# One program without a barrier ahead of the mixers of a bidirectional encoder layer

## The diff under test

The semaphores of the first part are cleared by POOL while the program runs and used again by the mixers, and the barrier is gone. The steps of `mix` are split: keys, state products (one for both directions, taken into a state for each with a weight of 0 or 1), the bias loads and the first attention steps are issued among the value tiles, and `h` is stored by token block, so that its memory comes free as tiles are done. The values' tiles run in the order 4, 5, 6, 7, 3, 2, 1, 0. `w_out` is loaded in four pieces of rows, the chunks' weights lie in four buffers (`SLOT`), and the down weights are issued after the later gate and up weights.

```diff
+    def recycle(self):
+        self.spent = list(self.semaphores)
+        numbers = [s.num for s in self.spent]
+        assert numbers == list(range(numbers[0], numbers[-1] + 1))
+        return range(numbers[0], numbers[-1] + 1)
...
-    h_hi, h_lo = mem.at("h_hi", 39, [P, KD, T], F32R), mem.at("h_lo", 71, [P, KD, T], F32R)
+    h = [mem.at(f"h{half}", at, [P, 4, 2, KD, P], F32R) for half, at in enumerate((71, 39))]
...
+        pool.sem_clear(spent).then_inc(recycled, 1)
...
+    def take_state(dve, j):
+        dve.wait_ge(local_done, j + 1)
+        if j:
+            dve.wait_ge(state_added, TAKEN * j)
+        for d in range(DIRS):
+            side = sh.sides[:, d, KEY_ORDER[j]:KEY_ORDER[j] + 1]
+            for half in range(2):
+                part = state[:, d, 2 * half:2 * half + 2]
+                found = banks[6 + half][:, 0:2 * (MLD + 1)].rearrange("p (h e) -> p h e", h=2)
+                if j == 0:
+                    dve.tensor_scalar(part, found, side, None, ALU.mult).then_inc(state_added, 1)
+                else:
+                    dve.scalar_tensor_tensor(out=part, in0=found, scalar=side, in1=part, op0=ALU.mult, op1=ALU.add)\
+                       .then_inc(state_added, 1)
...
+    def vector_third(dve):
+        for pair in range(2, PAIRS):
+            dve.wait_ge(k_turned, pair + 1)
+            dve.tensor_scalar(na_k_t[:, pair, 0:BANK], banks[pair][:], sh.gain_k[:], None, ALU.mult).then_inc(k_vector, 1)
+        take_state(dve, 4)
         dve.wait_ge(masked, 2)
+        dve.wait_ge(sh.m_loaded, 16 * DIRS * MLH)
         for d in range(DIRS):
             dve.tensor_tensor(weight[:, d], m_all[:, d], mask[:, d].unsqueeze(1).to_broadcast([P, MLH, P]), ALU.add)\
                .then_inc(arg_ready, 1)
+        maxima(dve, 0)
+        dve.wait_ge(q_read, 1)
         for d in range(DIRS):
             dve.wait_ge(carry_ready, d + 1)
-            dve.tensor_tensor(q_scaled[:, d], sh.q_t[:], carry[:, d], ALU.mult).then_inc(scaled_ready, 1)
+            dve.tensor_tensor(carry[:, d], q_t[:], carry[:, d], ALU.mult).then_inc(scaled_ready, 1)
+        take_state(dve, 5)
+        maxima(dve, 1)
+        normalise(dve, 0)
+        take_state(dve, 6)
...
+    def local_state(pe, j):
+        c = KEY_ORDER[j]
+        pe.wait_ge(keys_ready, j + 1)
+        sh.wait_read(pe, sh.first_v + V_ORDER.index(c))
+        if j == 0:
+            pe.wait_ge(units.cols_ready, 4)
+            pe.wait_ge(units.ones_ready, 3)
+        else:
+            pe.wait_ge(state_added, TAKEN * j)
+        for h in range(MLH):
+            last = pe.matmul(local(h), keys[:, c - 1, h], sh.v[:, c, h], start=True, stop=True)
+        last.then_inc(local_done, 1)
...
+    def tensor_within(pe, i):
+        if i == 3:
+            local_state(pe, 1)
+        if i == 4:
+            local_state(pe, 3)
+        if i == 5:
+            turn_keys(pe, 0)
+            turn_keys(pe, 1)
+        if i == 6:
+            scores(pe, 0)
+        if i == 7:
+            local_state(pe, 6)
+    def tensor_beside(pe, i):
+        if i == 0:
+            own_queries_and_keys(pe)
+        if i == 1:
+            other_keys(pe, 0)
+            other_keys(pe, 1)
+        if i == 2:
+            local_state(pe, 0)
+            other_keys(pe, 2)
+            other_keys(pe, 3)
+        if i == 3:
+            local_state(pe, 2)
+            other_keys(pe, 4)
+            other_keys(pe, 5)
+        if i == 4:
+            other_keys(pe, 6)
+            turn_rest(pe)
+        if i == 5:
+            turn_keys(pe, 2)
+            turn_keys(pe, 3)
+            local_state(pe, 4)
+        if i == 6:
+            local_state(pe, 5)
+            own_scores(pe)
+            scores(pe, 1)
...
-        def states(d):
+        def sums(d):
+            pe.wait_ge(scaled_ready, d + 1)
+            pe.wait_ge(weighted_ready, d + 1)
+            if d == 0:
+                pe.wait_ge(state_added, TAKEN * (NC - 1))
+            sh.wait_read(pe, sh.first_v + NC - 1)
             for h in range(MLH):
-                for c in range(1, NC):
-                    last = pe.matmul(sum_bank(d, h), sh.k_weighted[d][:, c - 1, h], sh.v[:, c, h], start=(c == 1), stop=(c == NC - 1))
-                if h % 2:
-                    last.then_inc(states_done, 1)
...
+        sp.wait_ge(sh.recycled, 1)
+        prefetch.load_down(sp, 0)
+        sp.wait_ge(sh.u_ready, MLH)
         sp.dma_start(gn[:].rearrange("p h e -> p (h e)"), gn_dram.rearrange("o h e -> (o h e)").partition_broadcast(P))\
           .then_inc(gn_loaded, 16)
         prefetch.ffn_gain(sp)
-        prefetch.mix_weights(sp)
+        width = 2 * GRID_W - 1
+        sp.wait_ge(sh.tile_done, sh.first_v + 3)
+        for h in range(NAH):
+            sp.dma_start(bias[heads[h % 2], h // 2],
+                         bass.AP(tensor=rpb_dram.tensor, offset=h * ROWS * SLOTS * width,
+                                 ap=[[1, GRID_W], [width, ROWS * SLOTS], [1, GRID_W]])).then_inc(bias_loaded[h // 2], 16)
+        sp.wait_ge(keys_done, NC - 1)
+        prefetch.load(sp, 0)
+        for rows in reversed(range(4)):
+            sp.wait_ge(sh.tile_done, sh.first_v + V_ORDER.index(rows) + 1)
+            prefetch.mix_weights(sp, rows)
         sp.wait_ge(sums_done, DIRS)
-        sp.wait_ge(bias_ready, PAIRS)
-        prefetch.weights(sp)
+        for c in range(1, 3):
+            prefetch.load(sp, c)
...
-        states(0)
-        scores(0)
+        scores(pe, 2)
         sums(0)
-        scores(1)
-        states(1)
+        sums(1)
         turn(0)
-        sums(1)
-        scores(2)
+        scores(pe, 3)
         turn(1)
         for n in range(STEPS):
-            if n and n + AHEAD < STEPS:
-                scores(n + AHEAD)
-            if n and n + 1 < STEPS:
-                turn(n + 1)
-            values(n)
-            if n == 0:
-                scores(AHEAD)
-            if n == 4:
+            if n < STEPS - 1:
+                values(n)
+            if n + AHEAD < STEPS:
+                scores(pe, n + AHEAD)
+            if n + 2 < STEPS:
+                turn(n + 2)
...
+        load_weights(sp, 3)
+        sp.wait_ge(mixed, HALVES)
+        weights.load_down(sp, 1)
+        weights.load(sp, 4)
+        weights.load_down(sp, 2)
+        for c in range(5, COUNT):
+            load_weights(sp, c)
+            load_down(sp, c - 2)
+        load_down(sp, COUNT - 2)
+        load_down(sp, COUNT - 1)
...
-    second = second_half(nc, mem, sh, units, first, down, x, norm_mix, w_in, b_gates, conv_w, conv_b, gq, gk, w_q, w_k,
-                         halo, order, ident, banks)
-    run(nc, first, second)
-    mem.clear_semaphores()
+    second = second_half(nc, mem, sh, units, first, down, spent, x, norm_mix, w_in, b_gates, conv_w, conv_b,
+                         gq, gk, w_q, w_k, halo, order, ident, banks)
+    mem.recycled = mem.spent
     weights = Prefetch(mem, w_out, w2_gate, w2_up, w2_down, norm_ffn2)
-    mixers = mix(nc, mem, sh, units, rpb, gn, ident, banks, weights)
+    mixers = sh.mixers = mix(nc, mem, sh, units, rpb, gn, ident, banks, weights)
     last = finish(nc, mem, sh.x, mixers, weights, norm_final, out, out_stored, ident, banks)
-    run(nc, mixers, last)
+    run(nc, (first, second, mixers, last))
```

More of the change, by code:

```diff
@@ L98, in __init__, with run @@
         self.sync, self.gpsimd, self.scalar, self.vector, self.tensor = sync, gpsimd, scalar, vector, tensor
-def run(nc, first, second):
+def run(nc, phases):
     with nc.Block() as block:
@@ L105, in _ @@
         def _(sp):
-            first.sync(sp)
-            second.sync(sp)
+            for phase in phases:
+                phase.sync(sp)
         @block.gpsimd
         def _(pool):
-            first.gpsimd(pool)
-            second.gpsimd(pool)
+            for phase in phases:
+                phase.gpsimd(pool)
         @block.scalar
         def _(act):
-            first.scalar(act)
-            second.scalar(act)
+            for phase in phases:
+                phase.scalar(act)
         @block.vector
         def _(dve):
-            first.vector(dve)
-            second.vector(dve)
+            for phase in phases:
+                phase.vector(dve)
         @block.tensor
         def _(pe):
-            first.tensor(pe)
-            second.tensor(pe)
+            for phase in phases:
+                phase.tensor(pe)
 A11, A12, A21, A22 = (0, 0), (0, 1), (1, 0), (1, 1)
@@ L996, in second_half @@
     tiles = [8, 2, WINB, WINB, 1, 1, TT]
-    outputs = [(s, t) for s, count in enumerate(tiles) for t in range(count)]
+    outputs = [(s, V_ORDER[i] if s == V_ML else i) for s, count in enumerate(tiles) for i in range(count)]
     first_output = [sum(tiles[:s]) for s in range(len(tiles))]
-    bank_of = [t % 4 if s == C_IN else t % 2 if s in (GATES, V_ML) else (n - first_output[V_NA] + 2) % 6
+    bank_of = [t % 4 if s == C_IN else (n - first_output[s]) % 2 if s in (GATES, V_ML) else (n - first_output[V_NA] + 2) % 6
```

(177 more changed lines are left out.)

472 lines of the change are left out of this document (204 added, 268 removed).

## The program it belongs to

```python
def reference(x, ...):
    for l in range(DEPTH):                       # DEPTH = 1, x is 1 x 1024 x 1024, float32
        x = x + 0.5 * swiglu(rmsnorm(x, norm_ffn1[l]), w1_gate[l], w1_up[l], w1_down[l])
        h = rmsnorm(x, norm_mix[l])
        proj = h @ w_in[l]
        c_ml, v_ml, o_ml, g_ml, q_na, k_na, v_na = jnp.split(proj, SPLITS, axis=-1)
        y_ml = mlstm_mixer(c_ml, v_ml, o_ml, g_ml + b_gates[l], conv_w[l], conv_b[l],
                           w_q_ml[l], w_k_ml[l], gn_ml[l])
        y_na = na_mixer(q_na, k_na, v_na, gq_na[l], gk_na[l], rpb[l])
        x = x + jnp.concatenate([y_ml, y_na], axis=-1) @ w_out[l]
        x = x + 0.5 * swiglu(rmsnorm(x, norm_ffn2[l]), w2_gate[l], w2_up[l], w2_down[l])
        x = rmsnorm(x, norm_final[l])
    return x
```

## The kernel as it stood

| | us |
|---|---|
| median of 3 runs | 1034.14 (1033.73 to 1035.9) |
| profiled execution, its own time | 1036.8 |
| its span on the slowest core (core 2) | 1035.0 |
| PE busy | 986.1 (95%) |
| DVE busy | 688.4 (67%) |
| ACT busy | 447.6 (43%) |
| POOL busy | 382.7 (37%) |

### Profiler output for the unedited kernel

One profiled execution on the slowest core, in us unless ns is written; L12 is line 12 of the kernel. 1 busy time (PEld: TensorE's weight loads), 2 busy tenths in 40 slices (PEclk: granted clock), 3 DMA queues, 4 the chain that ended last, 5 costly groups with the idle time before them and its releaser, 6 DMA issues. The chain is left out here.

```text
span 1035.0 us, 12104 instructions; the slowest of 8 cores (1025.8 to 1035.0 us)
## 1 busy us (share of the span) xinstructions
PE 986.1 (95%) x4517; PEld 805.1 (78%) x4517; DVE 688.4 (67%) x870; ACT 447.6 (43%) x682; POOL 382.7 (37%) x203
## 2 busy tenths in 40 slices
PE   5989999999999999999999999999999998899886
PEld 4868888888888888877888888887877877667665
DVE  5897866766766767666777767742897426568443
ACT  7743334244243243243334433732428333586463
POOL 0246636736735645315454034000100015026543
PEclk9999999999999999999999999999999999999998
DMA  8204233332322412399963335003236009998970
GB/s 248 78 0 153 106 107 94 115 99 92 125 89 92 151 63 92 112 309 305 315 162 92 97 90 149 0 1 103 85 82 177 8 13 209 309 290 263 306 247 20
DMA packets 100652, 141.03 MB, mean 136 GB/s; under 512 B 20497, under 2 KB 68818, under 8 KB 99186
## 3 DMA queue, kind: packets, MB, share of 16 engines
q1 hardware_dynamic: 91378, 122.79, 39.2%
q10 hardware_dynamic: 9024, 17.30, 5.6%
q0 software_dynamic: 192, 0.16, 0.1%
HBM read 119.43 MB, written 20.81 MB: 135 GB/s over the span
## 5 line engine op out<-in xcount | busy, mean ns | idle before, releaser
L89 PE MATMUL bank<-b_hi,a_w_hi 128*128 128x512 f32 x560 | 218.5, 390 | 5.4 <-ACT gate_acc L409 3.9
L90 PE MATMUL bank<-b_lo,a_w_hi 128*128 128x512 f32 x560 | 218.6, 390 | 0.0
L91 PE MATMUL bank<-b_hi,a_w_lo 128*128 128x512 f32 x560 | 218.5, 390 | 0.0
L89 PEld LDWEIGHTS bank<-b_hi,a_w_hi 128*128 128x128 f32 x560 | 105.6, 189 | 28.0 <-issue 6.2
L91 PEld LDWEIGHTS bank<-b_hi,a_w_lo 128*128 128x128 f32 x560 | 105.6, 188 | 22.1
L90 PEld LDWEIGHTS bank<-b_lo,a_w_hi 128*128 128x128 f32 x560 | 105.4, 188 | 21.8
L89 PE MATMUL bank<-down_hi,act_hi 128*128 128x512 f32 x308 | 120.2, 390 | 2.1 <-DVE down_lo L825 1.8
L91 PE MATMUL bank<-down_hi,act_lo 128*128 128x512 f32 x308 | 119.9, 389 | 0.0
L90 PE MATMUL bank<-down_lo,act_hi 128*128 128x512 f32 x308 | 119.9, 389 | 0.0
L800 POOL TENSOR_TENSOR down_sum<-down,down 128x1024 f32<-128x1024 f32 (+1 forms) x30 | 73.6, 2456 | 107.9 <-DVE down_lo L825 96.1
L346 POOL TENSOR_TENSOR a_w_sum<-raw_up 128x512 f32<-128x512 f32 x50 | 69.3, 1391 | 113.6 <-PE bank L91 71.8
(11 more groups left out here) (298 smaller groups left out, 1913.6 us busy)
## 6 DMA issues: line engine op xcount, KB each, us to landing
raw_act<-act_scratch ACTq DMA_DIRECT2D x30, 512.0 KB, 4.6
act_scratch<-act_sums SPq DMA_DIRECT2D x11, 1280.0 KB, 4.7
proj_raw<-w_in SPq DMA_DIRECT2D x48, 256.0 KB, 5.7
raw_up<-w_up SPq DMA_DIRECT2D x11, 1024.0 KB, 7.1
f_raw<-w_gate SPq DMA_DIRECT2D x11, 1024.0 KB, 13.4
f_raw<-w_up SPq DMA_DIRECT2D x11, 1024.0 KB, 16.4
f_down<-w_down SPq DMA_DIRECT2D x11, 1024.0 KB, 13.2
raw_gate<-w_gate SPq DMA_DIRECT2D x10, 1024.0 KB, 5.8
```

The lines of the kernel that those rows point to most:

```text
L89: pe.matmul(out, w_hi, r_hi, start=first, stop=False)
L90: pe.matmul(out, w_hi, r_lo, start=False, stop=False)
L91: return pe.matmul(out, w_lo, r_hi, start=False, stop=last)
```

## Forecast, written ahead of the run

The prediction took TensorE's work and waits, 114 us, to bound the part behind the output product, more than the DMA's 92 us. Output product near 889 us plus 114 us gave 1003 us, range 992 to 1016.

## On the chip

The kernel now needs 1.2% more time.

The kernel became slower: 1047.19 us in the median, against 1035.46 us for the kernel before. The ratio of the two is 1.0118, with a 95% interval of 1.0101 to 1.0134. The medians also hold executions in which one die ran slower, whatever the kernel; the ratios leave them out. The forecast was 1003 us.

The account below looks back on a forecast made before the run.

Parts of the forecast that it names:

- the output product done 23 us earlier: End of the output product: near 889 us instead of about 912 us, after work removed or moved and a longer values' stage.
- 114 us behind it: Behind the output product: TensorE's remaining work of about 106 us plus most of 10.4 us of waits, more than the DMA needs.
- the step that failed: Attention steps behind the barrier: work removed or moved was counted; no term was given for a change of pace.
- The move of work out of the mixers: Chain after the barrier: the barrier gap goes, one set of state matmuls goes, and the rest moves under the values' tiles.
- 4 us for the barrier: At the barrier: the change takes away a gap of about 4 us.
- 12 us for the state products: Chain after the barrier: one of two sets of 56 state matmuls goes, the other moves under the values' tiles; 12 us.
- the other 12 us: Chain after the barrier: the bias, first two attention steps and addition of the window to the bias move out; 12 us.
- The price in the values' stage: Values' stage: it gets about 5 us longer, set against the savings.
- The strongest way to the slower side: Values' tiles: small DVE steps beside POOL's bias additions hold TensorE up and DMA idles; slower by over 0.2% had chance 0.04.
- The figure of 1042 us: Whole kernel: about 1042 us if small DVE steps among the values' tiles hold TensorE up and the DMA idles.
- loads of 27 MB end 92 us later: Behind the output product: about 27 MB remain to load, at 296 GB/s 92 us, ending near 981 us.
- a short tail: After the last loads: gate and up weights come first and only a down block last, so the tail is shorter; no size.

## Afterwards

### Why the prediction was wrong

The prediction said 1003 us, with the output product done 23 us earlier, near 889 us, and 114 us behind it. The kernel was 1.18% slower than before (1047.19 us). On the median core the output product was done 9.1 us later (923.6 us against 914.5 us) and the second feed-forward layer took 119.4 us against 115.7 us.

**The main cause, and the step that failed: the attention steps were taken to run at their old pace, or faster, once two of them had moved.** The sum put a change of their pace at nothing, and gave no reason. They ran slower. A turn is the transposition of one step's probabilities, and the second one opens the attention work behind the mLSTM sums. From the second turn to the end of the output product the kernel after took 56.0 us, the kernel before 38.2 us, as medians of the cores. In the new order VectorE finds the maxima of step n+4 before it copies the turned tile of step n+1, and ScalarE takes the exponentials of step n+4 before its own copy. Those maxima need scores that TensorE has only just issued, and TensorE's next turn, that of step n+2, waits for the copy. In the kernel before, the turn behind the scores was that of step n+1 and needed only the copy of step n, which stood ahead of the maxima. So now scores, maxima, copy, turn and values follow one another in a ring. Step by step VectorE waited 2.4 to 5.1 us for scores, and TensorE 0.6 to 2.8 us for the copy, on the slowest core. With only the two copies moved ahead of maxima and exponentials, the stretch fell to 39.9 us and the time went from 1.0118 to 0.9979 of the time before: 1.4%, more than the whole loss. The prediction counted instructions that left the stretch and didn't follow what each remaining one waits for in the new order, though the diff turns `turn(n + 1)` into `turn(n + 2)`.

**The granted clock made the ring longer.** TensorE stood idle between short bursts, and the granted clock over the stretch was 0.76 in the median, where it was 1.00 before. Ten value matmuls took 2.34 us at the lower of the two levels (1.2 GHz) and 1.28 us at the upper (2.4 GHz). The Trainium skill, in "TensorE: Matmul & The Clock Gate", under "Part 1: The HAM clock gate", says that the gate sets the rate by how busy the engine has recently been; the rows agree, with the clock at 0.72 in the twenty microseconds in which TensorE waited most. With matmuls added into the waits the clock stayed at 0.97 to 1.00 and the stretch fell to 50.8 us, so the clock was worth at least 5 us. It isn't the first cause: one core with the copies moved took 43.7 us at a clock of 0.83, one core of the kernel after 51.6 us at 0.89. With the copies moved the clock rose to 0.91 in the median.

**The move of work out of the mixers was right in sign and too large in size.** The prediction gave 28 us to the barrier, the state products, the bias and the first steps together. From the last read of the values to the second turn, 26.3 us became 9.4 us: 16.9 us, 11.1 us less than forecast. No run moved the pieces one at a time, so the share of each isn't shown. By difference, if 4 us for the barrier and 12 us for the state products are kept, the other 12 us, for the bias and the first two steps, hold about 1 us; a single slow operation of VectorE (2.73 us) was no measure for them.

**The price in the values' stage was put at about 5 us and was 9.6 us.** The stage runs from the first to the last read of a value tile: 46.8 us became 56.4 us. TensorE was already busy there without a gap (40.00 of 40 us from 800 to 840 us in the kernel before), so each piece moved in costs its full time: 6.4 us for 56 issues of state products, 1.0 us for the own block's scores and 2.5 us for the scores of two attention steps make 9.9 us. These durations stood in the trace of before.

**The strongest way to the slower side was named wrongly.** It was said that small VectorE steps would hold TensorE up among the values' tiles. TensorE was busy there for 20.00 of 20 us, from 840 to 860 us. The figure of 1042 us was near, for another reason.

**What lay behind the output product was bound by loads on the cores at full clock, and not by TensorE.** The prediction had loads of 27 MB end 92 us later, a short tail, and 114 us of TensorE's own. The 92 us held: on the five cores looked at, the DMA fills at 916 to 923 us and empties 89 to 94 us later. The tail was not short. From the landing of the last weights to the end it was 27.8 us in the median of the cores, and 24.7 us in the kernel before. With the down weights behind the gate and up weights of their turn, ScalarE takes each down block in its program order ahead of the activation and the splitting of later weights, and waited 26.8 us in all for down blocks on the slowest core; in the kernel before it had waited 26.0 us for gate and up weights. Three runs show the loads as the limit. With 6 MB of weights left out the layer took 110.8 us in place of 119.4 us. With the copies moved it took 117.9 us; with the down blocks issued first on top of that, 113.4 us, with a tail of 21.5 us; with the fourth chunk's load issued about 10 us earlier on top of the moved copies, 113.6 us. Where the granted clock was 0.80 TensorE was the limit again: with the copies moved and the 6 MB left out, two such cores still took 117.0 us, and the six others 110.8 to 112.7 us.

The early loads brought the end of the loading no nearer: from the end of the output product to the landing of the last weights it took 91.8 us, in the kernel before 90.5 us. The DMA was at 0.06 and 0.00 from 880 to 920 us on the slowest core, as later loads waited for the attention's end, and the layer's end stayed tied to that moment.

**What would have been left without the ring.** With the copies moved, the output product was done at 908.2 us, 6.3 us earlier than before and not 23. The terms above account for that: 11.1 us too much moved out, 4.6 us too little for the values' stage, 1.6 us of longer steps (39.9 us against 38.2 us), less 0.8 us by which the values' stage began earlier, make 16.5 of the 16.7 us that are missing. The time itself was then 0.9979 of the time before, no clear gain.

### What to carry to other kernels

When steps of a pipeline are split or looked further ahead, write for one step the order on each engine and what every wait needs; if a copy that frees a buffer stands behind work that needs the newest product, the look-ahead is gone, however few instructions are left. Work moved under a stage in which the bounding engine has no gap costs its full duration there. An early load helps the end only as far as the queue keeps moving after it: look for the hole that opens between the loads that came early and those that couldn't.

### What was not expected of the hardware

In the profiled execution after, all four cores of one die held a granted clock of 0.80 to 0.81 through the second feed-forward layer, steady and between the two levels, although TensorE on core 1 was busy for 40.00 of 40 us; matmuls followed each other every 0.26 us in place of 0.23 us. The layer took 117.0 to 121.8 us on them and 114.4 to 120.4 us on the other die. The Trainium skill, in "TensorE: Matmul & The Clock Gate", Part 1, describes a third clock of 13/16, which is 0.8125, set for a whole die by a peak-current limit. The 0.81 agrees, and so do the four cores here. But with the copies moved ahead and 6 MB of weights left out, only cores 0 and 1 of that die had 0.80 in this layer and cores 2 and 3 had 0.98 and 0.99, so the lower clock wasn't always that of a whole die.

Splitting the same 2,048 columns on VectorE took 2.27 us alone and 4.62 to 6.33 us when a subtraction of POOL (L2240) ran in the same time. VectorE and then POOL, on core 1:

```profile
1012.55 2.27 DVE L2174 TENSOR_TENSOR f_w_lo<-f_raw,f_w_hi 128x2048 fp32r<-128x2048 f32 x1
...
1017.86 4.62 DVE L2174 TENSOR_TENSOR f_w_lo<-f_raw,f_w_hi 128x2048 fp32r<-128x2048 f32 x1 [1.32 <-ACT f_w_hi L2168]
...
1022.73 6.33 DVE L2174 TENSOR_TENSOR f_w_lo<-f_raw,f_w_hi 128x2048 fp32r<-128x2048 f32 x1
```

```profile
1015.73 4.59 POOL L2240 TENSOR_TENSOR f_d_lo<-f_down,f_d_hi 128x2048 fp32r<-128x2048 f32 x1 [5.58 <-ACT f_d_hi L2252]
1021.84 5.06 POOL L2240 TENSOR_TENSOR f_d_lo<-f_down,f_d_hi 128x2048 fp32r<-128x2048 f32 x1 [1.52 <-ACT f_d_hi L2252]
```

The POOL operation from 1015.73 us ends at 1020.32 us, and the VectorE operation begun at 1017.86 us ends 2.2 us after that, as long as it takes alone. The Trainium skill, in "SBUF — State Buffer", under "SBUF: two separate sides", calls the port pair that the two engines share an exclusive lock for the whole instruction; these rows agree. With six MB of weights left out, VectorE was busy for 19.53 of 20 us in the middle of the layer on core 0, so at 111 us VectorE, lengthened so, may have become the next limit. That reading rests on busy time alone and wasn't tested.
